# A weight stream in packets of 4 KB instead of 8 KB

**Profile.** One profiled execution on the slowest core, in us unless ns is written; L12 is line 12 of the kernel. 1 busy time (PEld: TensorE's weight loads), 2 busy tenths in 40 slices (PEclk: granted clock), 3 DMA queues, 4 the chain that ended last, 5 costly groups with the idle time before them and its releaser, 6 DMA issues.

```text
span 811.0 us, 7402 instructions; the slowest of 8 cores (807.2 to 811.0 us)
## 1 busy us (share of the span) xinstructions
PE 536.6 (66%) x3152; PEld 236.1 (29%) x3152; DVE 200.9 (25%) x471; ACT 55.9 (7%) x136; POOL 102.3 (13%) x87
## 2 busy tenths in 40 slices
PE   1999999789787764769778556585854042506135
PEld 1867753333332321247322001132422010000000
DVE  0101000320320110100000100144556955170531
ACT  0001000200311100100000000011112000000000
POOL 1000000011000000000000000000051578283000
PEclk9999999999887878789959665697765575555555
DMA  8999999999999999999999999999999999999992
GB/s 275 332 329 339 341 337 349 333 338 334 343 345 341 335 338 335 344 339 334 344 343 344 339 338 339 343 339 334 333 345 339 337 333 340 344 339 341 331 333 106
DMA packets 38478, 268.51 MB, mean 331 GB/s; under 512 B 5037, under 2 KB 5486, under 8 KB 6318
## 3 DMA queue, kind: packets, MB, share of 16 engines
q1 hardware_dynamic: 27936, 199.16, 72.5%
q0 software_dynamic: 9840, 68.42, 24.9%
q10 hardware_dynamic: 670, 0.47, 0.2%
HBM read 267.75 MB, written 0.28 MB: 331 GB/s over the span
## 4 chain that ended last, share of the span: by engine, by line
DMA 57%; PE 32%; DVE 5%; ACT 2%; SPq 1%; issue 1%; POOL 1%; POOLq 0%; DVEq 0%; ACTq 0%
DMA t_ring<-stream 33%; DMA t_ring<-peer_v,t_experts 16%; PE big L533 10%; PE big L546 10%; PE acc L498 5%; DMA t_ring_own<-stream 4%; DMA t_ring_x<-stream 4%; PE big L671 2%; DVE t_ring L1242 1%; SPq L440 1%; PE big L823 1%; PE acc L520 1%; PE fold L487 1%; DVE t_ring_x L1242 1%; POOL t_ring L1291 0%
## 5 line engine op out<-in xcount | busy, mean ns | idle before, releaser
L823 PE MATMUL big<-t_ring,t_diag 128*32 128x512 f32 x160 | 34.6, 967 | 114.5 <-DVE t_diag L1250 101.6
L1291 POOL DMA_INDIRECT t_ring<-peer_u,t_experts x20 | 31.4, 1571 | 428.3 <-PE acc L498 402.1
L498 PE MATMUL acc<-t_ring,t_x_own 128*32 128x512 f32 x432 | 63.4, 677 | 21.2 <-DMA t_ring<-stream 21.2
L976 DVE STREAM_TRANSPOSE t_partial<-acc 128x512 f32<-128x512 f32 (+1 forms) x37 | 25.9, 699 | 199.2 <-PE acc L498 180.3
L1242 DVE CUSTOM_DVE_ANT_0 t_ring<-t_ring,t_x_rep 128x2048 f32<-128x2048 f32 x20 | 45.7, 2290 | 63.3 <-DMA t_ring<-peer_u,t_experts 63.2
L533 PE MATMUL big<-t_x_all,t_ring 128*128 128x256 f32 x224 | 52.6, 395 | 0.1
L533 PEld LDWEIGHTS big<-t_x_all,t_ring 128*128 128x128 f32 x224 | 43.7, 198 | 9.4 <-issue 3.2
L823 PEld LDWEIGHTS big<-t_ring,t_diag 128*32 128x32 f32 x160 | 4.3, 134 | 142.4 <-DVE t_diag L1250 78.0
L546 PE MATMUL big<-t_ring,t_x_all 128*128 128x512 f32 x96 | 42.8, 599 | 0.0
L1291 POOL DMA_INDIRECT t_ring<-peer_v,t_experts x20 | 26.0, 1300 | 35.2 <-PE big L823 21.0
L498 PE MATMUL acc<-t_ring,t_y_sum 128*32 128x512 f32 x88 | 19.0, 951 | 13.2 <-DMA t_ring<-stream 12.3
(11 more groups left out here) (288 smaller groups left out, 593.6 us busy)
## 6 DMA issues: line engine op xcount, KB each, us to landing
t_ring<-stream SPq DMA_DIRECT2D x139, 1024.0 KB, 33.2
t_ring_x<-stream SPq DMA_DIRECT2D x18, 1024.0 KB, 33.3
t_ring_mem<-stream SPq DMA_DIRECT2D x14, 1024.0 KB, 33.0
t_ring_mid<-stream SPq DMA_DIRECT2D x4, 1024.0 KB, 29.4
t_ring_flat<-stream SPq DMA_DIRECT2D x4, 1024.0 KB, 33.5
t_ring_own<-stream SPq DMA_DIRECT2D x4, 1024.0 KB, 34.6
t_x_all<-x_all SPq DMA_DIRECT2D x1, 2048.0 KB, 10.4
t_mem_t<-mem_t SPq DMA_DIRECT2D x1, 2048.0 KB, 31.4
```

The costliest lines, as they stand in the source:

```text
L498: mm = pe.matmul(acc[lit(name) % 2][j * TOK:(j + 1) * TOK, :], tokens[:, GRP * m + j, :], w[:, j * 512:(j + 1) * 512], start=m == 0, stop= ...
L823: mm = pe.matmul(big[1][q * TOK:(q + 1) * TOK, :], diag[:, pair % 2, j, :], rows[:, q * 512:(q + 1) * 512], start=pair + j == 0, stop=pair ...
L976: dve.transpose(partial[:, n % 2, 0:cols], acc[n % 2][:, 0:cols]).then_inc(acc_taken[n % 2], 1)
L1291: pool.indirect_dma_start(place(unit), None, a["peer_" + table], bass.IndirectOffsetOnAxis(ap=experts[:, pair, j:j + 1], axis=0)).then_inc ...
```

**Timings so far.**

| what | before |
|---|---|
| time, median of 3 runs | 814.97 us (814.14 to 815.79) |
| the profiled execution's own time | 812.92 us |
| its span on the slowest core | 811.0 us (cores 807.2 to 811.0) |
| TensorE busy | 536.6 us (66%) |
| VectorE busy | 200.9 us (25%) |
| GpSimd busy | 102.3 us (13%) |
| bytes moved, mean rate over the span | 268.51 MB, 331 GB/s |
| DMA packets | 38478 |

**Computes.**

```python
def reference(x, mem, ...):
    ...
    mix = hybrid_mixer(x, ...)          # sparse attention and latent attention, merged by gates, one projection
    x = layer_norm(ALPHA * x + mix, ...)
    x = layer_norm(ALPHA * x + memory_attention(x, mem, ...), ...)
    x = layer_norm(ALPHA * x + peer_ffn(x, w_query, sub_keys, expert_u, expert_v), ...)
    return x                            # (1, 256, 2048), float32
```

**Patch.** Each unit of 1 MB lies in HBM as two blocks of 512 KB, each with half of every partition's row. One transfer still brings one unit to the same place in SBUF, but a partition's 8 KB come as two pieces of 4 KB that lie 512 KB apart in HBM. The destination, the order of the units, the slots and the semaphores stay.

```diff
                 wait_slot_free(sp, u)
-                sp.dma_start(place(u), a["stream"][u, :, :]).then_inc(unit_in[SLOT[u]], 16)
+                sp.dma_start(place(u).rearrange("p (h c) -> p h c", h=2), a["stream"][u, :, :, :].rearrange("h p c -> p h c")
+                             ).then_inc(unit_in[SLOT[u]], 16)
...
-    return np.stack([parts[n][m] for n, m in STREAM])
+    return np.stack([parts[n][m].reshape(P, 2, UNIT // 2).transpose(1, 0, 2) for n, m in STREAM])
```

**Forecast.** The prediction took the kernel to be bound by its DMA transfers, at 340 GB/s, with bytes and compute waits unchanged. Its only added term was 1 us for the extra packets, giving 815.8 us, range 811 to 824.

**After the run.** The kernel now needs 1.6% more time.

| what | before | after |
|---|---|---|
| time, median of 4 runs | 814.81 us (814.14 to 815.79) | 829.53 us (828.24 to 831.34) |
| ratio, 95% interval | | 1.0158 [1.0119, 1.0196] |
| spans of the 8 cores | 807.2 to 811.0 us | 821.8 to 827.9 us |
| DMA packets | 38478 | 62158 |
| bytes moved, mean rate | 268.51 MB, 331 GB/s | 268.51 MB, 324 GB/s |

The account below looks back on a forecast made before the run.

Parts of the forecast that it names:

- the cost of a packet: In the stream's DMA queue: a fixed 0 to 4 ns per packet, 0 to 6 us for 23,680 more packets, taken as 1 us.
- the limit looks like one on bytes: On the DMA engines: the reason given for taking only 1 us of the 0 to 6 us for added packets.
- a limit on bytes would hide it: On the DMA engines: bytes set the limit, so the added packets' fixed cost hardly shows, 1 us; within 0.2% had chance 0.42.
- no wait moves: At the compute engines: the change neither removes a byte nor moves a wait of theirs; no time was given for it.
- The addresses: In HBM: where a packet lies costs little, as scattered 8 KB gathers reach 337 GB/s; neither help nor hurt much.
- The amount in flight: In the stream's queue: with fixed descriptors, issue to landing falls from 33.2 to some 17 us; engines should not run dry.
- the cost paid in full: On the DMA engines: strongest way to a slower end, 4 ns for each packet, about 821 us; slower had chance 0.33.

**Why the prediction was wrong.**

**The main cause.** A packet costs its DMA engine some 8 to 9 ns beside its bytes, and in this kernel, whose engines are busy from start to end, nearly all of that was added to the time. Cutting each 8 KB row into two pieces took the stream from 340 to 333 GB/s. With only the first 169 of 185 units cut, and the hand-over from the stream to the gathers left as before, the kernel took 825.46 us against 815.65: 9.8 of the 14.7 us that the whole change cost (829.53 against 814.81). By the rates, 8.1 ns for each added packet, it would be 11.0 us. Cut into four pieces, the same units took 848.75 against 817.09 us and 321 GB/s.

**The step that failed: the cost of a packet.** The prediction put it at 0 to 4 ns, then used 1 us of the 0 to 6 us, because "the limit looks like one on bytes". That term measured 9.8 us for 169 of the 185 units, and by the rates 12.0 us for all (23,680 x 8.1 ns / 16 engines, an estimate). The 0 to 4 ns came from the mean of 670 small packets of the first 20 us, 37 ns each, less the time of their bytes at the stream's mean rate, 33 ns. That rate, 21.2 GB/s per engine, already holds the time for which packets of the stream are held up. The subtraction took off too much. Packets of known sizes that were not held up give the cost directly: 309 ns for 8 KB, 159 for 4 KB, 84 for 2 KB. The trace of the kernel before was enough for it: its packets of 4 bytes take 9 ns, those of 2 KB 84 and those of 8 KB 309 (medians), and four of 2 KB take 27 ns more than one of 8 KB, 9 ns for each of the three added.

**The argument that a limit on bytes would hide it.** This was the rival view taken as the likely one, and the runs refuse it. The Trainium skill (DMA: Bandwidth & Descriptors, Where 436 GB/s comes from) says that for transfers between HBM and SBUF the HBM side binds, at about 358 GB/s per core. By that alone the fixed cost, which at 340 GB/s would fit beside the waiting, costs nothing and the time stays at 815 us. The rates of 340, 333 and 321 GB/s with one, two and four pieces speak against that reading. The time in which packets are held up (mean less median) stayed at 75, 77 and 76 ns for each 8 KB, and came on top of the fixed cost.

**The claim that no wait moves.** The prediction said that the change moves no wait of the compute engines. It missed the hand-over from the stream to the gathers. While stream and gathers share the engines, packets are taken in turn by number (251 to 229 in 8 us), so pieces of 4 KB halved the stream's bytes for each of the gathers' 8 KB packets. The last unit landed 44.9 us behind the first gather instead of 30.4 (on the core that is slowest after the change), VectorE chose its last experts late, and the gathers behind the first 16 were issued late; the engines ran dry. With only the last 16 units cut, the kernel took 818.8 us against 815.65, ratio 1.0033 [1.0009, 1.0058], and the DMA share of its slowest core fell to 0.66 for 20 us. About 1 us of these 3 is the packets' own cost (16 x 128 x 8.1 ns / 16 engines), so the hand-over cost some 2 us there. In the whole change it is 2.7 to 3.9 us (14.7 less 12.0, or less 9.8 and 1.0).

**What held.** The addresses do not lower the rate: with the two pieces 256 bytes apart instead of 512 KB the stream ran at 332 GB/s (that kernel took 834.97 us, with a longer hand-over whose cause stays open). Fewer units in flight cost nothing: with 7 units of 8 KB packets in flight the time was 815.51 us against 815.65. The amount in flight did fall, but to 23.1 us from issue to landing and not to the 17 us that the prediction gave for a queue with a fixed number of descriptors. The rival named in the prediction, the cost paid in full, had the right mechanism; at 4 ns it was priced at less than half of what was measured. At 8.1 ns it gives 12.0 of the 14.7 us; the rest is of the size of the hand-over, which the prediction did not have.

**What to carry to other kernels.**

Where the DMA engines are busy to the end, as here, count packets as well as bytes, and take the price of one from undisturbed packets of two sizes rather than from a mean rate. Keep rows in as few descriptors as the layout permits. Where two queues share the engines, compare their packet sizes: here the one with smaller packets got the smaller share of the bytes (4 KB against 8 KB, one third), and if its last transfer is what starts the next stage, the engines can run dry behind it.

**What was not expected of the hardware.**

The units in flight did not go by a fixed number of descriptors. From issue to landing a unit took 33.2 us with 8 KB pieces, 23.1 us with 4 KB and 17.5 us with 2 KB, that is 10.8, 7.3 and 5.4 units at 1 MB per 3.08, 3.15 and 3.27 us (1.0486 MB at 340, 333 and 321 GB/s): the units in flight fall more slowly than the descriptors of a unit grow. Whether the queue or the free slots set these numbers is not shown: in the profile SyncE also waits for slots that TensorE frees, 170.6 us in total behind one line of matmuls (L498) before and 218.0 us behind the same line (L499) after.
